# Two-layer hybrid encoder with retrieved experts: preset rows with a semaphore each, the last norm in two steps

**Profile.** The page is one execution under the profiler, slowest core; times in us unless marked ns, Lnnn a source line. Parts: engine busy times, 40 slices in busy tenths (PEclk is TensorE's granted clock), DMA queues, the critical chain, the costliest instruction groups (busy, mean ns, idle before and its releaser), DMA issues.

```text
span 714.1 us, 7119 instructions; the slowest of 8 cores (650.7 to 714.4 us)
## 1 busy us (share of the span) xinstructions
PE 591.7 (83%) x2112; PEld 286.8 (40%) x2112; DVE 526.0 (74%) x1236; ACT 204.7 (29%) x446; POOL 313.7 (44%) x265
## 2 busy tenths in 40 slices
PE   8989999996999989788787877878996776676677
PEld 4667776775465534233222222223553231101112
DVE  5466979988968788696968778656246879787565
ACT  5386687652031313011020202001233030202001
POOL 4423442333534455454553634446224456644340
PEclk9989999999899999999999999999999796757658
DMA  8999899998999999999999999999988999999995
GB/s 265 327 381 377 339 359 374 320 362 311 415 422 420 422 420 422 420 424 419 423 420 423 419 424 418 424 419 418 419 336 318 424 421 421 423 419 423 421 423 208
DMA packets 44037, 279.26 MB, mean 391 GB/s; under 512 B 5792, under 2 KB 6304, under 8 KB 12640
## 3 DMA queue, kind: packets, MB, share of 16 engines
q0 software_dynamic: 36800, 261.37, 90.1%
q1 hardware_dynamic: 7200, 17.45, 7.2%
HBM read 278.54 MB, written 0.26 MB: 390 GB/s over the span
## 4 chain that ended last, share of the span: by engine, by line
PE 34%; DMA 30%; DVE 22%; issue 8%; ACT 2%; SPq 2%; POOL 1%; DVEq 0%; POOLq 0%; ACTq 0%
DMA uv<-experts,expert 25%; PE ps L1439 9%; DVE gain L971 6%; DMA bias_bc<-bias_rows 3%; PE ps L1445 3%; PE ps L1225 3%; PE ps L1226 3%; PE ps L1227 3%; DVE w_lo L796 2%; PE ps L1334 2%; DMA uv<-experts,expert_uv 2%; PE ps L1261 2%; DVE diag L992 2%; PE ps L1377 2%; PE ps L1232 1%
## 5 line engine op out<-in xcount | busy, mean ns | idle before, releaser
L509 POOL DMA_INDIRECT uv<-experts,expert x186 | 223.1, 1199 | 240.5 <-PE ps L1439 143.6
L1439 PE MATMUL ps<-uv,diag 128*128 128x512 f32 x512 | 248.7, 616 | 55.7 <-DVE diag L992 54.6
L971 DVE CUSTOM_DVE_ANT_0 gain<-uv,h_sb 128x1024 f32<-128x1024 f32 x192 | 234.6, 1222 | 55.3 <-DMA uv<-experts,expert 55.1
L1439 PEld LDWEIGHTS ps<-uv,diag 128*128 128x128 f32 x512 | 90.7, 192 | 196.2 <-DVE diag L992 128.0
L607 ACT ACTIVATE act_v<-dot 128x1 f32<-128x1 f32 x192 | 38.9, 202 | 360.2 <-DVE dot L971 356.3
L1445 PE MATMUL ps<-uv,diag 128*64 128x512 f32 x256 | 95.9, 848 | 44.8 <-DVE diag L992 38.3
L487 POOL DMA_INDIRECT raw<-pairs,pair_row x57 | 69.2, 1213 | 122.3 <-DVE w_lo L796 48.5
L796 DVE TENSOR_TENSOR w_lo<-raw,w_hi 128x1024 fp32r<-128x1024 f32 x72 | 85.4, 1219 | 28.0 <-ACT w_hi L555 27.1
L555 ACT ACTIVATE w_hi<-raw 128x1024 fp32r<-128x1024 f32 x72 | 75.1, 1061 | 22.1 <-PE ps L1227 15.5
L992 DVE TENSOR_SCALAR diag<-ident,act_v,gate 128x128 f32<-128x128 f32 x128 | 45.1, 352 | 34.1 <-ACT act_v L607 33.8
L1445 PEld LDWEIGHTS ps<-uv,diag 128*64 128x64 f32 x256 | 16.1, 170 | 117.9 <-DVE diag L992 103.4
(11 more groups left out here) (239 smaller groups left out, 577.9 us busy)
## 6 DMA issues: line engine op xcount, KB each, us to landing
raw<-stream SPq DMA_DIRECT2D x10, 512.0 KB, 9.8
gb<-ln_gb SPq DMA_DIRECT2D x8, 384.0 KB, 8.1
uv<-experts,expert POOLq DMA_INDIRECT x186, 16.4
keys<-keys SPq DMA_DIRECT2D x2, 1024.0 KB, 9.1
bias_bc<-bias_rows SPq DMA_DIRECT2D x4, 256.0 KB
raw<-pairs,pair_row POOLq DMA_INDIRECT x57, 9.6
ws_rows<-ws_rows SPq DMA_DIRECT2D x1, 768.0 KB, 17.8
x_sb<-x_win SPq DMA_DIRECT2D x1, 512.0 KB, 4.2
```

The source lines that it names most:

```text
L509: pool.indirect_dma_start(uv[:, n % UV, :], None, a[f"experts{layer}"], bass.IndirectOffsetOnAxis(expert[:, s:s + 1], 0), bounds_check=EXP ...
L971: nc.vector.tensor_tensor_reduce(gain[:], uv[:, r, 0:D], h[:], 1.0, 0.0, ALU.mult, ALU.add, dot[:, s:s + 1]).then_inc(dot_done, 1)
L1439: mm = nc.tensor.matmul(ps[:, ACC + half, :], diag[:, at_diag, :], uv[:, r, D + half * HALF:D + (half + 1) * HALF], start=s == 0, stop=last)
```

**Timings so far.**

- time, median of 3 runs: 720.21 us (717.36 to 723.89)
- profiled execution: its time, span of its slowest core: 716.97 us, 714.4 us
- spans of the cores: even 709.7 to 714.4 us, odd 650.7 to 653.4 us
- TensorE matmul busy: 591.7 us (83%)
- VectorE busy: 526.0 us (74%)
- ScalarE busy: 204.7 us (29%)
- GpSimd busy: 313.7 us (44%)
- DMA, slices 3 to 10 of 40 (36 to 178 us): 311 to 381 GB/s
- DMA, slices 11 to 29 (178 to 518 us): 415 to 424 GB/s
- chain that ended last: PE 34%, DMA 30%, DVE 22%, issue 8%

**Reference program.**

```python
h = rmsnorm(x, norm_mix_g[0])
z = gelu(h @ w_in + b_in)               # w_in 1024 x 6144
u, v = split(z)
v = layernorm(v, ln_g, ln_b)
x = x + (u * (blockwise w_s @ v + b_s)) @ w_out + b_out
h = rmsnorm(x, norm_ffn_g[0])
x = x + peer_ffn(h)                     # 8 heads x top 16 of 16384 experts, per token
x = x + swa_mixer(rmsnorm(x, norm_mix_g[1]))
x = x + peer_ffn(rmsnorm(x, norm_ffn_g[1]))
return rmsnorm(x, norm_out_g)
```

**Modification.** Three things. The four broadcast preset rows get a semaphore each, row 2 is loaded between chunks 7 and 8 and not behind chunk 9, and `preset_v` waits for its own row. GpSimd's one clearing of ring slots 10 to 17 becomes eight, and the last four wait until chunk 0 has landed. The last norm first multiplies by its weights into `xg`, once the squares are taken; then VectorE and ScalarE each multiply half of the columns by the reciprocal root.

```diff
+PRESETS_AT = 8
+CLEAR_LATER = 14
...
+        y_scaled = sem("y_scaled")
+        bias_bc_in = [sem(f"bias_bc_in{g}") for g in range(PRESET, V_GROUPS)]
...
+            def load_preset(g):
+                sp.dma_start(bias_bc[:, g - PRESET, :], a["bias_rows"][ROW_V + g].partition_broadcast(P)).then_inc(
+                    bias_bc_in[g - PRESET], DONE)
...
+                if n == PRESETS_AT:
+                    load_preset(PRESET)
                 sp.dma_start(raw[:, n, :], a["stream"][n]).then_inc(raw_in[n], DONE)
 
-            for g in range(PRESET, V_GROUPS):
-                sp.dma_start(bias_bc[:, g - PRESET, :], a["bias_rows"][ROW_V + g].partition_broadcast(P)).then_inc(
-                    bias_bc_in, DONE)
+            for g in range(PRESET + 1, V_GROUPS):
+                load_preset(g)
...
-            sp.wait_ge(y_done, 1)
+            sp.wait_ge(y_done, 2)
             sp.dma_start(out, yq).then_inc(y_out, DONE)
...
-            pool.memset(raw[:, FIRST:RAW, :], 0.0).then_inc(pool_cleared, 1)
+            for n in range(FIRST, CLEAR_LATER):
+                pool.memset(raw[:, n, :], 0.0).then_inc(pool_cleared, 1)
+            pool.wait_ge(raw_in[0], DONE)
+            for n in range(CLEAR_LATER, RAW):
+                pool.memset(raw[:, n, :], 0.0).then_inc(pool_cleared, 1)
...
-            pool.wait_ge(pool_cleared, 1)
+            pool.wait_ge(pool_cleared, RAW - FIRST)
...
                 act.wait_ge(v_gelu, 2 * (g - 1))
+                act.wait_ge(bias_bc_in[g - PRESET], DONE)
                 nc.scalar.activation(ps[:, bank, :], bias_bc[:, g - PRESET, :], ACT.Copy)
...
-                    if i == PER_GROUP:
-                        act.wait_ge(bias_bc_in, (V_GROUPS - PRESET) * DONE)
...
+            act.wait_ge(y_scaled, 1)
+            act.wait_ge(rstd_done, N_OUT + 1)
+            nc.scalar.activation(yq[:, piece_cut(1)], xg[:, piece_cut(1)], ACT.Copy,
+                                 scale=rstd[:, N_OUT:N_OUT + 1]).then_inc(y_done, 1)
...
+            dve.wait_ge(out_ssq_done, 1)
+            nc.vector.tensor_tensor(xg[:], ps[:, OWN_ACC, 0:QUARTER], gain_q[:], ALU.mult).then_inc(y_scaled, 1)
             norm_rstd(N_OUT, 0)
-            nc.vector.scalar_tensor_tensor(yq, ps[:, OWN_ACC, 0:QUARTER], rstd[:, N_OUT:N_OUT + 1], gain_q[:], ALU.mult,
-                                           ALU.mult).then_inc(y_done, 1)
+            dve.wait_ge(y_scaled, 1)
+            nc.vector.tensor_scalar(yq[:, piece_cut(0)], xg[:, piece_cut(0)], rstd[:, N_OUT:N_OUT + 1], None,
+                                    ALU.mult).then_inc(y_done, 1)
```

More of the change, by code:

```diff
@@ L334, in build @@
         out_bias_in = sem("out_bias_in")
-        bias_bc_in = sem("bias_bc_in")
+        y_scaled = sem("y_scaled")
+        bias_bc_in = [sem(f"bias_bc_in{g}") for g in range(PRESET, V_GROUPS)]
         bias_set = sem("bias_set")
```

**Estimate beforehand.** Where the preset rows act, it took TensorE to bound the kernel, and for one stretch a load. Terms 5.2 + 0.3 + 0.1 = 5.6 us off 720.2 gave 714.6 us, range 710.5 to 718.5.

**Outcome.** New time over old: 0.9933, so faster.

The changed kernel takes 712.98 us (median of 17 runs, 710.72 to 716.57); the kernel before, run beside it, takes 717.36 us. The ratio is 0.9933, 95% interval 0.9915 to 0.995, which is 4.8 us (3.6 to 6.1 us) of 717.36 us. A ratio is taken over the faster state of both kernels' runs and need not be the quotient of the two medians, which are 4.4 us apart. The profiled execution took 714.17 us, and its slowest core was core 2.

What follows compares the result with a forecast made beforehand.

Steps and rivals of the forecast that it cites:

- The main cause: ScalarE's 4.93 us wait for all four preset rows, with TensorE idle 3.31 us behind it, should go.
- The size of that term: Spacing of groups' extension products, 14.8 us against 9.3 us: 5.5 us excess, 0.3 us for earlier biases, 5.2 us won.
- The shift: The 5.2 us won at the preset rows should survive: DMA engines have room, gathers start when the top-k is ready.
- The last norm: At the end, the weights product fits beside the root and two halves replace the 0.75 us multiplication, saving 0.3 us.
- the price of ScalarE's half: ScalarE's half of the final multiplication, taken from a copy of 256 columns at 0.38 us, ends last.
- The clearing: Dividing GpSimd's clearing into parts may win VectorE up to 0.4 us at the start; 0.1 us counted.
- The way to a loss that was named: Earlier row delays chunks 8 and 9, row 3 near 36 us holds next group, expert stage absorbs the rest: 721 us.

**Why the prediction was right or wrong.**

**The main cause, right.** ScalarE needed one preset row at about 32 us and waited for all four. In the profiled execution of the kernel before, the last landed at 34.4 to 36.7 us on the even cores, and TensorE idled for 1.3 to 3.8 us behind the copy. Giving each row a semaphore of its own, and nothing else, took 0.993 (0.989 to 0.9971) of the time before, 711.4 us against 716.5 us, as good as the whole change at 0.9933. With everything but the preset part the kernel took 1.0003 (0.9971 to 1.0035) of the time. What makes the last row late is GpSimd's gathers: with the single wait kept, but the gathers held back until the four rows were in, no even core waited for a row, and the kernel took 0.9944 (0.9918 to 0.9971) of the time before.

**The size of that term, somewhat high.** The prediction took 5.2 us from the spacing of two groups' extension products on core 0: 5.5 us of excess, less 0.3 us for the biases of the earlier groups. There the change took 4.9 us off (14.75 to 9.87 us), the time lost to the lower clock with it. What stays is an excess of 0.6 us and not 0.3: the next spacing is 9.27 us (50.17 - 40.90). The chip gave 4.8 us (3.6 to 6.1 us). Single cores had lost between 2.9 us and 6.1 us to the wait in one execution, read against 13.8 us without it from the first extension products to the third, and the time of the kernel is that of whichever even core ends last; core 0 was one of the two that had lost most.

**The time itself, in part luck.** The 714.6 us forecast were 5.6 us off 720.2 us, the median of three runs. The median of 17 runs of the kernel before was 717.36 us, 2.9 us lower. So the measured 712.98 us lies 1.6 us below the forecast although less was saved than forecast. How near the time came says little of the gain.

**Which edit does it, left open by the prediction.** It named the earlier load and the separate wait together. The separate wait does it: with the loads in their old order and separate waits the time was 0.993 of before, and with row 2 loaded earlier and one wait it was 1.0008. Row 2 was in time at its old place too.

**The shift survives, right where it arises.** The first expert gather of core 0 starts at 164.05 us, where it was 168.63 us: 4.6 us. On core 4 it is 4.6 us earlier, on core 6 3.0 us. The DMA-bound stage after it moves 421 GB/s from 178 to 500 us on core 0, before and after, and gave nothing back. Core 0's span fell by 6.1 us (714.4 to 708.3 us); where the further 1.5 us arose is not shown. On core 2, the slowest of the profiled execution, nothing is seen of the gain: its first expert gather starts at 166.56 us, where it was 166.30 us, and its span is 711.9 us against 709.7 us. Its spacing from the first to the third extension products did fall, from 16.7 to 14.3 us, but the first of them began 2.6 us later (29.08 us against 26.44 us), as chunk 7 had landed later. That start lay between 26.2 and 28.6 us on the even cores of the other kernels, with either order of the loads, so two single executions of one core can hide a gain of this size.

**The last norm, mis-sized.** The prediction had 0.3 us. It is 0.19 us, within 0.01 us on every core: 3.07 us from the start of the last expert product to the output's issue became 2.88 us. That the product with the weights hides beside the root was right, it takes 0.69 us and ends with it. The step that failed was the price of ScalarE's half, taken from a row of 256 columns at 0.38 us: this one took 0.51 us and started 0.06 us after VectorE's, which was done in 0.35 us. The row of 0.38 us was no such copy: it is the gelu of the extension (`v_ext`), read from the accumulator and with no scale of its own, while this one reads SBUF and multiplies each partition by its own scale. Which of these differences costs the 0.13 us no run shows.

**The clearing, nothing won.** The prediction counted 0.1 us of up to 0.4 us, and gave no row for either. Kernel before and changed kernel, timelines of core 0 at the start:

```profile
1.27 6.93 POOL L517 MEMSET raw<- 128x8192 f32 x1
...
6.99 1.29 DVE L849 TENSOR_SCALAR rstd_diag<-ident,rstd 128x128 f32<-128x128 f32 x1
...
22.28 1.07 ACT L555 ACTIVATE w_hi<-raw 128x1024 fp32r<-128x1024 f32 x1 [0.30 <-DMA raw<-stream]
...
26.79 3.67 PE L1261 MATMUL ps<-raw,hT_ext 128*64 128x256 f32 x32
```

```profile
8.24 0.29 DVE L864 TENSOR_SCALAR rstd_diag<-ident,rstd 128x128 f32<-128x128 f32 x1
...
8.92 3.62 POOL L529 MEMSET raw<- 128x1024 f32 x4 [4.02 <-DMA raw<-stream]
...
22.59 1.07 ACT L567 ACTIVATE w_hi<-raw 128x1024 fp32r<-128x1024 f32 x1 [0.60 <-DMA raw<-stream]
...
27.09 3.67 PE L1279 MATMUL ps<-raw,hT_ext 128*64 128x256 f32 x32 [0.22 <-DVE hT_ext L1047]
```

VectorE's operation does get faster, from 1.29 to 0.29 us: before, it ended at 8.28 us, just after the clearing at 8.20 us. (It starts later in the changed kernel because the input did: VectorE's first operation is at 5.79 us, where it was at 4.77 us.) But chunk 7 is split when its load lands, at 22.28 and 22.59 us, and the extension products start 4.5 us after that in both. A faster start only waits longer for the loads. With the divided clearing and the new last norm but the old preset part they started at 26.80 us, where it was 26.79 us.

**The way to a loss that was named, hardly taken.** Chunk 8 does come later on some cores: in the changed kernel ScalarE waits 0.86 us for it on core 2 and 1.88 us on core 4, and not on cores 0 and 6. But it is split there by 29.1 us, and TensorE does not start on it before 35.0 us on any even core. On core 2 ScalarE then waits 1.51 us for chunk 10, and the spacing is 14.3 us and not 13.8. Row 3 was in time: on core 0 ScalarE copies it at 38.16 us without a wait there.

**What to carry to other kernels.**

Give every load that is used at its own time a semaphore of its own: one wait for the sum of several is a wait for the last, and here the last of four took 22.9 us to land where the median took 15.8 us. Before moving a load ahead of others, look when the piece in question lands; it may be in time where it is, and the wait alone is at fault. A gain on one core of a multi-core kernel is an estimate: read the same stretch on every core that can end last. And take the base of a forecast from more than three runs where the gain is smaller than their spread.

**What the runs showed of the hardware.**

Loads of one queue are slowed by another engine's gathers. In the kernel before on core 0, 27 to 36 us, 368 gather packets took 73.8% of the DMA engines' time and moved 2.74 MB, while 513 packets of SyncE's queue took 27.8% and moved 0.92 MB; in the execution with the gathers held back the last 256 KB row landed 16.6 us after its issue, and not 22.9 us. Worked out from these shares over 16 engines and 9 us, a gather packet held an engine for 0.29 us and one of SyncE's for 0.08 us, at 7.4 KB and 1.8 KB a packet (MB by packets). The Trainium skill, "DMA: Bandwidth & Descriptors", section on queues, rings and completion order, says that each DMA engine takes turns between the queues it has work for, a packet at a time. By that rule the queue with the larger packets gets more of the time, and the trace fits it, 73.8% against 27.8%; the turns themselves are not seen, and SyncE's queue had more packets, 513 against 368.

A clearing on GpSimd can hold up one VectorE operation and leave another alone. On core 0 before, the scaling of the identity took 1.29 us and ended 0.08 us after the clearing of 6.93 us. In the five kernels with the clearing in one piece it began between 6.40 and 7.87 us on 38 of 40 cores and ended at 8.28 or 8.29 us on each of them; in the two with eight pieces, where none was running then, it took 0.28 or 0.29 us on all 16. The low part of chunk 0, a subtraction of two tiles in SBUF, ran at 10.02 us on core 0 of the changed kernel beside the second clearing (8.92 to 12.54 us) and took 1.22 us, its usual mean. The Trainium skill, "SBUF — State Buffer", section on who interferes with whom, has a port pair that the two engines share and lock for a whole instruction; `tensor_scalar` can take it, and an operation with two inputs in SBUF contends with a GpSimd instruction that reads SBUF, not with one that only writes. The trace agrees on both as far as times can show it, with 1.29 us against 0.29 us and with 1.22 us; the ports themselves are not seen.
